# Delta rule: the sample's masked k in eight places, and a last inverse level that makes only the transpose

### Which function is being tuned?

```python
m = lower + jnp.eye(GDN_CHUNK)                 # lower: strictly lower, from k, beta and the decay
rhs = jnp.concatenate([vc * bc[..., None], kb * jnp.exp(gc)[..., None]], axis=-1)
sol = lax.linalg.triangular_solve(m, rhs, left_side=True, lower=True, unit_diagonal=True)
u, w = sol[..., :dv], sol[..., dv:]

def step(s, xs):
    q_i, k_i, u_i, w_i, g_i, qk_i = xs
    v_new = u_i - jnp.einsum('bhcd,bhde->bhce', w_i, s)
    o_i = (jnp.einsum('bhcd,bhde->bhce', q_i * jnp.exp(g_i)[..., None], s)
           + jnp.einsum('bhcs,bhse->bhce', qk_i, v_new))
    g_last = g_i[..., -1]
    s = (s * jnp.exp(g_last)[..., None, None]
         + jnp.einsum('bhcd,bhce->bhde', k_i * jnp.exp(g_last[..., None] - g_i)[..., None], v_new))
    return s, o_i
```

### What was edited?

The masked k gets eight places, and GpSimd makes all eight without waiting for the products; its only wait is for the last projection, whose weights the places overwrite. The last level of the inverse leaves out half 0 of X, on TensorE and on VectorE, and the semaphore of half 0 counts one less per tile.

```diff
-        kdb = over[:, SB * H * P:(SB + 1) * H * P].rearrange("p (h n) -> p h n", h=H)
-        vnT = over[:, (SB + 1) * H * P:(SB + 2) * H * P].rearrange("p (h n) -> p h n", h=H)
+        kdb = over[:, SB * H * P:2 * SB * H * P].rearrange("p (b h n) -> p b h n", b=SB, h=H)
+        vnT = over[:, 2 * SB * H * P:(2 * SB + 1) * H * P].rearrange("p (h n) -> p h n", h=H)
...
+        def below_done(t, l):
+
+            return (LV - 1) * t + l + 1
...
                     pe.wait_ge(pool_C, done(t, l))
-                    pe.wait_ge(dve_T, done(t, l - 1))
+                    pe.wait_ge(dve_T, below_done(t, l - 1))
...
                     pe.wait_ge(act_W, copied(t, l))
-                    heads(lambda h: psX[:, 0, h].rearrange("p (b n) -> p b n", n=1 << l),
-                          TT, lambda h: even(Wm[:, l % 2, h], l))
+                    if l < count(t) - 1:
+                        heads(lambda h: psX[:, 0, h].rearrange("p (b n) -> p b n", n=1 << l),
+                              TT, lambda h: even(Wm[:, l % 2, h], l))
...
-                        heads(lambda h: (psV, psQ)[b % 2][:, h], lambda h: kdb[:, h], lambda h: vn[:, h]).then_inc(s_state_pe, 1)
+                        heads(lambda h: (psV, psQ)[b % 2][:, h], lambda h: kdb[:, b, h], lambda h: vn[:, h]).then_inc(s_state_pe, 1)
...
                     for b, ready_b in ((0, dve_T), (1, dve_TT)):
+                        if b == 0 and l == count(t) - 1:
+                            continue
...
-                pool.wait_ge(state_in, 16)
+                pool.wait_ge(qkv_done, 3 * NT)
+                pool.drain()
                 for b in range(SB):
-
-                    if b:
-                        pool.wait_ge(s_state_pe, b)
-                    else:
-                        pool.drain()
-                    pool.tensor_scalar(kdb, kd[:, TP % 2], rows_b[:, b:b + 1], None, ALU.mult).then_inc(s_state_kd, 1)
+                    pool.tensor_scalar(kdb[:, b], kd[:, TP % 2], rows_b[:, b:b + 1], None, ALU.mult).then_inc(s_state_kd, 1)
```

### Where does the old version spend its time?

One profiled execution on the slowest core, in us unless ns is written; L12 is line 12 of the kernel. 1 busy time (PEld: TensorE's weight loads), 2 busy tenths in 40 slices (PEclk: granted clock), 3 DMA queues, 4 the chain that ended last, 5 costly groups with the idle time before them and its releaser, 6 DMA issues. The chain is left out here.

```text
span 2726.6 us, 42889 instructions
## 1 busy us (share of the span) xinstructions
PE 2447.1 (90%) x15383; PEld 1786.5 (66%) x15383; DVE 805.1 (30%) x2519; ACT 612.7 (22%) x1268; POOL 738.8 (27%) x725
## 2 busy tenths in 40 slices
PE   6999999998458999898998499999999999997797
PEld 5888888888445555444444377877877877876343
DVE  3554555542124443223333311111111111110122
ACT  2333333331023232122122011111111111111333
POOL 0222222221134544325522222222223222221000
PEclk9999999996579999999999699999999999999899
DMA  5000000110179998978841499999999999998111
GB/s 209 13 13 17 17 17 17 9 42 13 54 249 304 303 305 259 347 265 263 277 137 63 147 301 289 311 300 312 297 293 302 297 314 292 312 300 255 54 52 50
DMA packets 339191, 522.96 MB, mean 192 GB/s; under 512 B 34450, under 2 KB 273106, under 8 KB 338132
## 3 DMA queue, kind: packets, MB, share of 16 engines
q1 hardware_dynamic: 278948, 380.71, 42.1%
q0 software_dynamic: 41648, 121.28, 16.9%
q10 hardware_dynamic: 18432, 18.88, 2.1%
HBM read 451.32 MB, written 69.44 MB: 191 GB/s over the span
## 5 line engine op out<-in xcount | busy, mean ns | idle before, releaser
L2697 PE MATMUL p_pG<-p_xT,kept_wg 128*128 128x128 f32 (+2 forms) x2080 | 288.6, 298 | 0.0
L2697 PE MATMUL p_pU<-p_xT,kept_wu 128*128 128x128 f32 (+2 forms) x2080 | 287.5, 297 | 0.0
L2697 PEld LDWEIGHTS p_pU<-p_xT,kept_wu 128*128 128x128 f32 x2080 | 280.6, 191 | 0.0
L2697 PEld LDWEIGHTS p_pG<-p_xT,kept_wg 128*128 128x128 f32 x2080 | 280.1, 192 | 0.4 <-issue 0.4
L2705 PE MATMUL p_pY<-kept_wd,p_hT 128*128 128x512 f32 x520 | 240.6, 606 | 18.4 <-DVE p_hT L2918 18.2
L2671 POOL DMA_INDIRECT p_xg<-scratch_n,p_rows x105 | 99.9, 951 | 454.9 <-DVE p_rows L2897 230.0
L2878 ACT ACTIVATE p_y<-p_pY,p_w_a 128x1024 f32<-128x1024 f32 x65 | 72.4, 1114 | 539.0 <-PE p_pY L2705 539.0
L2918 DVE TENSOR_TENSOR p_hT<-p_sg,p_pU 128x384 f32<-128x384 f32 (+2 forms) x65 | 31.1, 479 | 510.8 <-PE p_pU L2697 510.8
L1541 POOL DMA_INDIRECT at_kt<-in_cacheT,at_rows x128 | 122.5, 957 | 203.0 <-PE at_ssS L1751 143.2
L2705 PEld LDWEIGHTS p_pY<-kept_wd,p_hT 128*128 128x128 f32 x520 | 93.7, 190 | 122.1 <-issue 93.1
L2676 POOL DMA_INDIRECT scratch_acc<-p_y,p_rows_y x65 | 103.3, 1590 | 248.2 <-DVE p_yb L2932 152.0
(11 more groups left out here) (485 smaller groups left out, 3703.1 us busy)
## 6 DMA issues: line engine op xcount, KB each, us to landing
kept_wg<-in_w_gate SPq DMA_DIRECT2D x65, 1024.0 KB, 8.8
kept_wu<-in_w_up SPq DMA_DIRECT2D x65, 1024.0 KB, 10.3
kept_wd<-in_w_down SPq DMA_DIRECT2D x65, 1024.0 KB, 8.7
at_kt<-in_cacheT SPq DMA_DIRECT2D x320, 160.0 KB
at_vt<-in_cache SPq DMA_DIRECT2D x320, 128.0 KB
at_kt<-in_cacheT ACTq DMA_DIRECT2D x64, 160.0 KB
at_vt<-in_cache ACTq DMA_DIRECT2D x64, 128.0 KB
p_wq<-in_w_qkv SPq DMA_DIRECT2D x3, 2048.0 KB, 19.7
```

Source lines behind the costliest of these rows:

```text
L2697: i = pe.matmul(ps[:, m, 0:n], w[:, u, k, m * P:(m + 1) * P], xT[:, u, k, 0:n], start=(k == 0), stop=(k == KD - 1))
```

### How long did it take before?

| what | value |
|---|---|
| median of 3 runs | 2732.75 us (2726.89 to 2734.15) |
| the profiled execution | 2728.44 us, span 2726.6 us |
| TensorE busy in the span | 2447.1 us (90%) |
| 450 to 530 us (a full step and more): TensorE busy, clock | 77.22 of 80 us, 1.00 |
| 590 to 648 us (step of tile 7): TensorE busy, clock | 51.49 of 58 us, 0.76 |
| 662 to 698 us (sample's v and output): TensorE busy, clock | 33.00 of 36 us, 0.50 |
| 698 to 729 us (the eight states): TensorE, GpSimd, VectorE busy, clock | 17.34, 10.93, 9.36 of 31 us, 0.50 |
| all eight masks | 8, of 1562 ns (median), the first at 649.5 us, the last at 723.8 us |
| first load of the next stage | issued at 740.5 us |

### Did it help?

Faster: a run takes 0.93% less time than it did.

| | before | after |
|---|---|---|
| median of 5 runs | 2733.09 us (2726.89 to 2734.19) | 2708.92 us (2703.39 to 2713.23 without one of 5085.5) |
| ratio | 1 | 0.9907, 95% interval 0.9891 to 0.9922 |
| the profiled execution | 2728.44 us, span 2726.6 us | 2708.92 us, span 2707.1 us |
| start of tile 7's step | 598.29 us | 591.33 us |
| start of the sample's step | 647.26 us | 642.90 us |

A step starts here with TensorE's first inverse product, `psW` from `ident` and `CT`. One of the five executions after the change took 5085.5 us, for a cause that isn't known; it counts in the median of five but in neither the range nor the ratio, and the median of the other four is 2706.16 us.

The account below looks back on a forecast made before the run. It took TensorE as the bound in whole prompt tiles, and a GpSimd mask and TensorE product chain in the sample's step; 14 + 6 + 3 = 23 us less gave 2709 us, 2702 to 2717 us in 8 of 10 cases.

Parts of the forecast that it names:

- 14 us from the state loop: Sample's state loop: seven rounds lose about 2.0 us each as TensorE goes from product to product at clock 0.50.
- 6 us from the full steps: Last level of the inverse in full steps: four of eight products go, 0.85 us of TensorE, seven times.
- 3 us from the last two steps: Last level in tile 7's and the sample's steps: 1.2 us and about 1.7 us less.
- the masks' wait: State loop: GpSimd makes all eight masks by near 663 us, before the first product at 699 us, so they leave the path.
- 1.7 forecast: Last level in the sample's step at half clock: about 1.7 us less, since the transposes behind it become the limit.
- forecast 1.2 us shorter: Last level in tile 7's step, where TensorE waits for VectorE: half of VectorE's 0.75 us goes too, 1.2 us less.
- The strongest way to a slower end: Attention stage runs longer at clock 0.5 after earlier, denser TensorE work, losing over 25 us: about 2738 us; slower 0.01.

### Why was the prediction right?

The forecast was 2709 us, 23 us below before; 2708.92 us were measured, ratio 0.9907 (0.9891 to 0.9922), which is worth 25.4 us. The forecast added up three terms: 14 us from the state loop, 6 us from the full steps and 3 us from the last two steps. The traced executions say how far each was right.

- **The main cause is the masks' wait.** The state loop makes the products and the additions of the sample's eight states. Before, each of its seven rounds held a wait of 1.71 us of TensorE for GpSimd, whose one place was free only after the product. With eight places alone the kernel took 2712.99 us against 2730.71 us, ratio 0.9939, and the loop shrank from 29.6 to 12.1 us; with the shorter last level alone the loop stayed at 29.6 us and the ratio was 0.9957.
- **The loop's gain was forecast at 14 us and is 17.6 us.** The forecast let TensorE go from product to product at 1.75 us, at half clock. The first two products did start 1.71 us apart. Then the clock rose from 0.50 to 1.00 at 696 us, the products fell to 1.06 us, and VectorE's additions, 1.12 us each, became the limit. The mechanism was right; the term was mis-sized by 3.6 us since a clock of 0.50 was taken for the whole loop. The rise came with products that follow each other: with all masks ready but each product waiting for the addition before it, the clock stayed at 0.50, a round took 3.35 us and the loop 26.6 us. So the masks made ahead give most of their gain only together with products that run beside the additions.
- **Four products less in a full step were forecast at 0.85 us, seven times, 6 us.** Full steps in which the clock stayed at 1.00 went from 69.8 to 68.9 us, 0.9 us each, and tile 7's step started 7.0 us earlier. Of this 0.65 us was there before the first level, where the change does nothing yet, which leaves 6.3 us.
- **The last two steps were forecast at 3 us and together gave none.** The sample's step up to the first state product went from 51.8 to 50.0 us, 1.85 us for 1.7 forecast. From its last level on the clock was 0.50 in both executions, and in the three other traced kernels with the shorter level this step took 49.9 us as well, so this term held. With eight places alone, and so with the whole last level, it took 49.35 us, but there the clock stood at 1.00 for some 4 us behind the level. Tile 7's step, forecast 1.2 us shorter, was 2.6 us longer, at a mean clock of 0.67 for 0.72; worked out from these means, an estimate, 34 of its 51.6 us passed at half clock, for 27 of 49.0 us before. The step that failed is the reading of its gain from instructions alone. It took 49.0 and 50.1 us in the two traced kernels with the whole last level and 51.6, 51.7, 51.6 and 54.3 us in the four with the shorter one, all four with the same instructions in it. Whether the shorter level itself lengthens the stretches at half clock was not tested and stays open.
- **The stage ended 23.9 us earlier, for 23 forecast:** 0.65 + 6.3 - 2.6 + 1.85 + 17.6 = 23.8 us. Behind the stage the lead of this pair of executions shrank: it was 21.6 us at the first gather of the experts, 20.7 us at the last stage's first load and 19.5 us at the end. Of these 4.4 us 2.3 went in the attention stage, from its first load to that gather. It took 798.9 us before and 801.2 us after, and in six traced kernels with the same instructions there between 796.9 and 804.0 us. With eight places alone the lead held, 15.5 us at the stage's end and 15.7 us at the program's. So the loss looks like spread of single executions; what causes it was not tried.
- **The strongest way to a slower end**, a clock that would stay low in the attention stage and cost over 25 us, did not come: the attention stage took 2.3 us more. The clock did take a few us in the stage before it. The 2738 us named for this case ask for a loss of 29 us from the forecast, not 25.

The agreement to 0.1 us is luck: 3.6 us more from the loop and 3.8 us less from tile 7's step cancelled, the runs of the kernel after spread over 9.8 us, and without the run of 5085.5 us their median is 2706.2 us, 2.8 us below the forecast.

### What carries over to other kernels?

When a chain of three engines repeats (make an operand, multiply, add), look at which wait ends last and give that operand more places; a second place took 15.8 of the 17.6 us here, since with one mask in hand GpSimd masks while TensorE multiplies, and a round lasts as long as the slowest engine's part, the mask's 1.54 us. The gain shows only if the other two engines can overlap as well, with two banks for the product: without that overlap the loop took 26.6 us in place of 11.9. Where TensorE was always busy and the clock steady, the four products taken out of a step were worth their own duration, 0.9 us. In tile 7's step, where the clock changed, a forecast of 1.2 us from instruction times missed by 3.8 us.

### What did the runs show of the hardware?

**The clock stayed at half through 34 us of busy 8-column matmuls and rose some 3 us into the state products.** The columns of the rows below are: stretch, us, TensorE, weight loads, VectorE, ScalarE and GpSimd busy with their instructions, granted clock, DMA share, GB/s. After the change, in the stretch of 8-column matmuls, the first products of the loop, and the rest:

```profile
657.00:691.00 34.00, 31.95 (x148) 31.49 (x148) 1.38 (x2) 0.27 (x1) 1.12 (x1) 0.50 0.00 1
691.00:696.00 5.00, 4.22 (x20) 4.12 (x21) 1.81 (x5) 2.16 (x10) 0.00 (x0) 0.50 0.00 0
696.00:705.00 9.00, 6.71 (x51) 5.91 (x50) 7.68 (x30) 0.00 (x0) 0.00 (x0) 1.00 0.00 1
```

TensorE is busy for 31.95 of 34 us, nearly all of it in matmuls of 8 columns that each follow a full weight load (16 in 3.4 us), and the granted clock stays at 0.50, 1.2 GHz. Some 3 us into the products of 128 columns of the state loop it goes to 1.00, 2.4 GHz. It rose in the same way, 3 to 4 us into the loop, with eight places alone and with two places, and in none of the three kernels whose products had gaps of 1.3 to 1.7 us. With eight places alone the clock also rose behind the last level of the sample's step and fell again in the 8-column matmuls, with TensorE busy all the time around the fall:

```profile
668.00:671.00 3.00, 2.48 (x23) 2.51 (x23) 0.00 (x0) 0.38 (x1) 0.00 (x0) 1.00 0.00 0
671.00:672.00 1.00, 1.00 (x8) 1.00 (x8) 0.00 (x0) 0.00 (x0) 0.00 (x0) 0.65 0.00 0
672.00:675.00 3.00, 3.00 (x16) 3.00 (x15) 0.00 (x0) 0.00 (x0) 0.00 (x0) 0.50 0.00 0
```

Sixteen of these matmuls took 1.85 us at 1.00 and 3.42 us at 0.50. A high busy share in the profile doesn't say that the clock is full.

**The clock also falls for some 3 us while TensorE is busy in full steps, and not in every one.** With eight places alone, in one full step:

```profile
502.00:504.00 2.00, 1.49 (x13) 1.52 (x14) 1.91 (x5) 0.32 (x1) 0.00 (x0) 1.00 0.00 0
504.00:507.00 3.00, 3.00 (x17) 3.00 (x16) 0.68 (x1) 0.05 (x1) 0.00 (x0) 0.51 0.01 3
507.00:508.00 1.00, 1.00 (x9) 1.00 (x8) 0.00 (x0) 0.00 (x0) 0.00 (x0) 0.77 0.00 0
508.00:510.00 2.00, 2.00 (x20) 2.00 (x19) 1.10 (x3) 0.00 (x0) 0.00 (x0) 1.00 0.00 0
```

Until 502.5 us TensorE had waited 1.63 us for VectorE. A step with such a fall lasts 71.4 us in place of 69.8 us, and 70.5 us in place of 68.9 us after the change. Two of the full steps had one before and two after, four in the execution with eight places alone, one in that with the waiting products. That is 1.6 us each. It explains most of the late start of the loop with eight places alone, 2.4 us later than before behind the same TensorE instructions: 0.5 us of it lay before the first level, two more falls gave 3.2 us, tile 7's step 1.2 us, and the sample's step took 2.5 us back, since the clock was at 1.00 for some 4 us in its 8-column matmuls (above). The wait of 1.63 us stands in six of the seven full steps of each execution. Of these 36 waits 13 were followed by a fall within about 2 us, and the full steps show no other fall, so the fall depends on something more that the timeline doesn't show.

The Trainium skill, "TensorE: Matmul & The Clock Gate", in its part on the clock gate, says of the clock's rise at a kernel's start that it is run-variable: one and the same kernel has more or fewer matmuls at the low clock from run to run. No run here shows a kernel's start that way. For changes later on these traces agree that the point isn't fixed by the instructions: four kernels with the same full steps had two, two, two and one falls in them, and 51.6, 51.7, 51.6 and 54.3 us for tile 7's step. The times go with it: of the four executions of the kernel after that make up its range, the two with a mean clock of 0.951 took 2703.4 us, the two with 0.948 took 2708.9 and 2713.2 us.
